# Output weights by casting transfers, caches and states through one compact buffer, reordered sample units and a halved last block in an eight-core trunk kernel

### Which function is being tuned?

```python
hn = rmsnorm(h, g_mix);  proj = hn @ w_in                 # 1024 -> 3072
hA, bA, cA, zA, vB, zB = split(proj)                      # 512 columns each
u = cA * hA;  uu = concat([conv_hist, u])                 # history: 2 rows
yA = bA * (uu[0:T]*w0 + uu[1:1+T]*w1 + uu[2:2+T]*w2 + b) * silu(zA)
vv = concat([pool_hist, vB])                              # history: 15 rows
pooled[g] = trailing_sum(vv, 2**(g+1)) / count - vB       # 4 groups of 128 channels
yB = (pooled[g] @ pool_w[g]) * pool_scale * silu(zB)
h = h + concat([yA, yB]) @ w_out
h = h + (p @ w_ple) * sigmoid(rmsnorm(h, g_ple) @ w_gate)
y = rmsnorm(h, g_final);  states: uu[-2:], vv[-15:]
```

### What was edited?

- The output weights no longer pass a staging view: GpSimd issues eight transfers that read float32 and write bf16 straight into `woutb`, in its unit 2.
- The eight cache loads become one load of `caches` (128 x 272) into a buffer `cch`; GpSimd copies from it to the histories. The sample states are copied to `cch` by GpSimd and leave in one store; the prompt states likewise.
- The sample tile's `u` and `v` lie in `wpb` and `pT[1]` instead of `wgb`. The ten gate and ple tiles are staged in eight views instead of four.
- In the sample units, transposes, pooled product and conversions stand at other places in the orders of the engines, and the gate weights are converted in units 5 to 8.
- The last block's gate and ple products, sum, square and final scale go by halves of 512 columns, the sum and the scale on VectorE, and its store by two halves. In the last units the transposes of a block stand ahead of the ple products of the one before.

```diff
-    cconvT = din("cconvT", [128, 4, 4, 2])
-    cpoolT = din("cpoolT", [128, 4, 4, 15])
+    caches = din("caches", [128, 272])
...
-    sconv_p = dout("sconv_p", [128, 4, 2])
-    spool_p = dout("spool_p", [128, 4, 15])
-    sconv_s = dout("sconv_s", [128, 4, 4, 2])
-    spool_s = dout("spool_s", [128, 4, 4, 15])
+    state_p = dout("state_p", [128, 68])
+    state_s = dout("state_s", [128, 272])
...
-        SUV = wgb[:, 5:8, :].bitcast(F32).rearrange("p k n -> p (k n)")
-        US = [SUV[:, c * 136:(c + 1) * 136].rearrange("p (s t) -> p s t", s=4) for c in range(4)]
-        VS = [SUV[:, 544 + g * 192:544 + (g + 1) * 192].rearrange("p (s t) -> p s t", s=4) for g in range(4)]
+        SUV = wpb[:, :, :].bitcast(F32).rearrange("p k n -> p (k n)")
+        SU3 = pT[1][:, :, :].bitcast(F32).rearrange("p k n -> p (k n)")
+        US = [SU3[:, c * 136:(c + 1) * 136].rearrange("p (s t) -> p s t", s=4) for c in range(3)]
+        US += [SUV[:, 768:904].rearrange("p (s t) -> p s t", s=4)]
+        VS = [SUV[:, g * 192:(g + 1) * 192].rearrange("p (s t) -> p s t", s=4) for g in range(4)]
+
+        cch = sb("cch", [128, 272], F32)
+        cu = cch[:, 0:32].rearrange("p (c s t) -> p c s t", c=4, s=4)
+        cv = cch[:, 32:272].rearrange("p (g s t) -> p g s t", g=4, s=4)
+        cup = cch[:, 0:8].rearrange("p (c t) -> p c t", c=4)
+        cvp = cch[:, 8:68].rearrange("p (g t) -> p g t", g=4)
...
-        first += [("in", c, s) for c in range(1, 4) for s in range(6)] + [("out", k) for k in range(8)]
+        first += [("in", c, s) for c in range(1, 4) for s in range(6)]
         rest = [("gate", k) for k in range(8)] + [("ple", k) for k in range(2)]
-        rest_views = [V_XO + 1, V_XO + 2, V_XO + 3, V_GFIN]
+        rest_views = [V_XO + 1, V_XO + 2, V_XO + 3, V_YT[0], V_YT[1], V_TH, V_GFIN, V_PIN, V_XO + 1, V_XO + 2]
         stages = first + rest
         view_of = {w: n % NV for n, w in enumerate(first)}
-        view_of.update({w: rest_views[n % 4] for n, w in enumerate(rest)})
+        view_of.update({w: rest_views[n] for n, w in enumerate(rest)})
...
                 e.wait_ge(v_m, 4 * i + 4)
                 if q == 0:
-                    for k in range(8):
-                        wait_converted(e, ("out", k))
+                    e.wait_ge(d_wo, 16 * 8)
...
                         n_transposes(tr_at[n])
                 elif n in w_at:
                     wout(w_at[n])
-                if n in g_at:
+                if n == NALL - 1:
+                    e.wait_ge(v_oT, o_on_pe(RL + 1))
+                    for hf in range(2):
+                        gate_half(RL, hf)
+                        ple_half(RL, hf)
+                elif n in g_at:
                     gate(g_at[n])
+                    if n > NU:
+                        o_transposes(w_at[n])
                     ple(g_at[n])
                 if 8 <= n <= NU:
                     pool_mm(n - 1)
                 if 1 <= n < NU:
                     for r in (2, 3):
                         proj(take("A", n, r), winA, c, r, src, T, pe_a)
-                if 1 <= n < 8:
+                if 1 <= n < 4:
                     pool_mm(n - 1)
                 if n < NU:
                     if n in w_at:
@@ -545,9 +573,13 @@
                         wait_converted(e, ("in", c, 4))
                         wait_converted(e, ("in", c, 5))
                         proj(take("hB", n), winB, c, 0, hnTh, HALO, pe_hB)
+                    if 4 <= n < 8:
+                        n_transposes(tr_at[n])
                     proj(take("B", n, 0), winB, c, 0, src, T, pe_b)
                     proj(take("B", n, 1), winB, c, 1, src, T, pe_b)
-                if n in w_at and not o_by_dma(w_at[n]):
+                if 4 <= n < 8:
+                    pool_mm(n - 1)
+                if n <= NU and n in w_at and not o_by_dma(w_at[n]):
                     o_transposes(w_at[n])
...
+            def square3_half(hf):
+
+                x = xo[:, RL % NXO, hf * 512:(hf + 1) * 512]
+                e.wait_ge(v_addl, hf + 1)
+                e.activation(out=hn[RL % 2][:, hf * 512:(hf + 1) * 512], in_=x, func=AF.Square,
+                             accum_out=st3[:, RL + hf:RL + hf + 1]).then_inc(a_sq3, 1)
...
+            for n in range(4, NS_DONE):
+                u_copy(n)
+                square1(norm_at[n])
+                conv0(n)
+                silu_a(n)
+                v_copy(n)
+                scale1(norm_at[n])
+                if n >= 5:
+                    convert_gate(2 * (n - 5) + 1)
+                silu_b(n)
...
+            square3(RL - 1)
+            e.wait_ge(g_p2, RL + 1)
+            e.wait_ge(a_sq3, RL)
+            for hf in range(2):
+                tanh_half(RL, hf)
+            for hf in range(2):
+                square3_half(hf)
...
+            def gate_add_last(hf):
+                x = xo[:, RL % NXO, hf * 512:(hf + 1) * 512]
+                t = th[:, hf * 512:(hf + 1) * 512]
+                e.wait_ge(a_th, 2 * RL + hf + 1)
+                e.wait_ge(pe_p, 2 * RL + hf + 1)
+                e.scalar_tensor_tensor(out=t, in0=t, scalar=1.0, in1=bank("P", RL, hf)[:, :], op0=ALU.add,
+                                       op1=ALU.mult).then_inc(v_gp, 1)
+                e.wait_ge(v_gp, 2 * RL + hf + 1)
+                e.tensor_tensor(out=x, in0=x, in1=t, op=ALU.add).then_inc(v_addl, 1)
+
+            def final_half(hf):
+                x = xo[:, RL % NXO, hf * 512:(hf + 1) * 512]
+                e.scalar_tensor_tensor(out=x, in0=x, scalar=st3[:, RL:RL + 1], in1=gfin[:, hf * 512:(hf + 1) * 512],
+                                       op0=ALU.mult, op1=ALU.mult).then_inc(v_fin, 1)
...
+            for n in range(4, NS_DONE):
+                u_mul(n)
+                stat1(norm_at[n])
+                taps(n)
+                b_mul(n)
+                copy_hnT(tr_at[n])
+                pooled(n - 1)
+                if n >= 5:
+                    convert_gate(2 * (n - 5))
+                if gof(n) < 2:
+                    window_sum(n)
+                mix_b(n - 1)
...
+            copy_hbT(RL)
+            gate_add_last(0)
+            gate_add_last(1)
+            stat3(RL - 1)
+            final(RL - 1)
+            a0, a1 = st3[:, RL:RL + 1], st3[:, RL + 1:RL + 2]
+            e.wait_ge(a_sq3, RL + 1)
+            e.tensor_scalar(out=a0, in0=a0, scalar1=1.0 / D, scalar2=EPS, op0=ALU.mult, op1=ALU.add).then_inc(v_s3a, 1)
+            e.wait_ge(a_sq3, RL + 2)
+            e.wait_ge(v_s3a, 1)
+            e.scalar_tensor_tensor(out=a0, in0=a1, scalar=1.0 / D, in1=a0, op0=ALU.mult, op1=ALU.add).then_inc(v_s3, 1)
+            e.wait_ge(g_p3, RL + 1)
+            for hf in range(2):
+                final_half(hf)
...
+            def state_of(n):
+
+                c, g = n % 4, gof(n)
+                e.wait_ge(d_states, 16)
+                e.wait_ge(v_u, n + 1)
+                e.tensor_copy(out=cup[:, c, :], in_=UP[c][:, 0, 512:514]).then_inc(g_st, 1)
+                e.wait_ge(a_v, n + 1)
+                e.tensor_copy(out=cvp[:, g, :], in_=VP[g][:, 0, 513:528]).then_inc(g_st, 1)
...
+            e.wait_ge(d_cch, 16)
+            for c in range(4):
+                e.tensor_copy(out=US[c][:, :, 0:2], in_=cu[:, c, :, :]).then_inc(g_cch, 1)
+                e.tensor_copy(out=VS[c][:, :, 1:16], in_=cv[:, c, :, :]).then_inc(g_cch, 1)
...
-                if n == 3:
-                    for k in range(4):
-                        convert(("out", k), woutb[:, k, :])
+                if n == 2:
+
+                    e.wait_ge(a_sq1, 4)
+                    e.wait_ge(a_hsq, 1)
+                    wait_landed(e, ("in", 3, 0))
+                    for k in range(8):
+                        e.dma_start(out=woutb[:, k, :], in_=w_out[k * 128:(k + 1) * 128, :]).then_inc(d_wo, 16)
+                if n == NS_DONE:
+                    e.wait_ge(g_cch, 8)
+                    e.wait_ge(v_u, n)
+                    e.wait_ge(a_v, n)
+                    for c in range(4):
+                        e.tensor_copy(out=cu[:, c, :, :], in_=US[c][:, :, 32:34]).then_inc(g_st, 1)
+                        e.tensor_copy(out=cv[:, c, :, :], in_=VS[c][:, :, 33:48]).then_inc(g_st, 1)
+                if n > 4 * LAST:
+                    state_of(n - 1)
...
+                if r == RL:
+                    for hf in range(2):
+                        e.wait_ge(v_fin, RL + hf + 1)
+                        e.dma_start(out=yp[row:row + 128, hf * 512:(hf + 1) * 512],
+                                    in_=xo[:, r % NXO, hf * 512:(hf + 1) * 512]).then_inc(d_y[r % NXO], 16)
+                    return
...
-            def states(n):
-                i, c = n // 4, n % 4
-                T_ = dims(i)[1]
-                g = gof(n)
-                if i == LAST:
-                    e.wait_ge(v_u, n + 1)
-                    e.dma_start(out=sconv_p[:, c, :], in_=UP[c][:, 0, T_:T_ + 2]).then_inc(d_statep, 16)
-                    e.wait_ge(a_v, n + 1)
```

(91 more changed lines are left out.)

185 lines of the change are left out of this document (106 added, 79 removed).

### What did one profiled run look like?

The page is one execution under the profiler, slowest core; times in us unless marked ns, Lnnn a source line. Parts: engine busy times, 40 slices in busy tenths (PEclk is TensorE's granted clock), DMA queues, the critical chain, the costliest instruction groups (busy, mean ns, idle before and its releaser), DMA issues.

```text
span 705.8 us, 11092 instructions; the slowest of 8 cores (696.6 to 705.8 us)
## 1 busy us (share of the span) xinstructions
PE 635.1 (90%) x3208; PEld 296.3 (42%) x3208; DVE 336.9 (48%) x586; ACT 351.7 (50%) x588; POOL 266.0 (38%) x307
## 2 busy tenths in 40 slices
PE   1878767369999999999999999999999999999992
PEld 1334553124444444444444444444444444444441
DVE  3355652144544454545554455445454554454553
ACT  4356442325555555555555555555555444444452
POOL 2042420315336533453335432643254325423443
PEclk9999998689999999999999999999999999999997
DMA  8899556986433643454434344534453322231122
GB/s 251 204 337 317 176 177 48 61 190 253 122 114 76 164 101 110 119 150 111 108 108 141 119 119 120 150 121 120 119 120 90 90 75 84 75 105 61 61 94 86
DMA packets 82155, 92.55 MB, mean 131 GB/s; under 512 B 62112, under 2 KB 62880, under 8 KB 82096
## 3 DMA queue, kind: packets, MB, share of 16 engines
q1 hardware_dynamic: 32464, 79.51, 37.8%
q10 hardware_dynamic: 49632, 12.33, 10.4%
HBM read 62.02 MB, written 17.48 MB: 113 GB/s over the span
## 4 chain that ended last, share of the span: by engine, by line
PE 78%; DMA 11%; SPq 4%; issue 2%; DVE 2%; ACT 1%; POOL 1%; POOLq 0%; ACTq 0%; DVEq 0%
PE PB L410 42%; PE PB L481 16%; PE PB L466 15%; DMA xn<-xp 5%; PE PB L494 4%; DMA yT<-w_in 3%; DMA xo<-w_ple 2%; SPq L1141 1%; SPq L1174 1%; PE PB L454 1%; POOL xo L1048 1%; ACT winA L671 1%; SPq L1173 0%; PE TR L429 0%; POOL st L997 0%
## 5 line engine op out<-in xcount | busy, mean ns | idle before, releaser
L410 PE MATMUL PB<-hnT,winA 128*128 128x512 bf16 x992 | 230.8, 387 | 7.8 <-ACT winA L671 7.8
L997 POOL TENSOR_TENSOR st<-st,nh 128x1 f32<-128x1 f32 x99 | 57.2, 577 | 281.4 <-DVE st L752 147.8
L410 PEld LDWEIGHTS PB<-hnT,winA 128*128 128x128 bf16 x992 | 98.2, 99 | 128.8 <-issue 17.5
L481 PE MATMUL PB<-wgb,hbT 128*128 128x512 bf16 x528 | 121.3, 383 | 1.8 <-DVE hbT L777 1.4
L466 PE MATMUL PB<-woutb,yT 128*128 128x512 bf16 x512 | 115.7, 379 | 1.2 <-DVE yT L873 1.2
L410 PE MATMUL PB<-hnT,winB 128*128 128x512 bf16 x512 | 115.7, 379 | 0.0
L1048 POOL TENSOR_TENSOR xo<-xo,th 128x1024 f32<-128x1024 f32 x33 | 77.7, 2353 | 31.7 <-DVE th L791 31.7
L481 PEld LDWEIGHTS PB<-wgb,hbT 128*128 128x128 bf16 x528 | 51.9, 99 | 65.6 <-issue 4.9
L784 DVE TENSOR_TENSOR xo<-PB,xo 128x512 f32<-128x512 f32 x66 | 45.5, 691 | 63.7 <-PE PB L466 63.7
L466 PEld LDWEIGHTS PB<-woutb,yT 128*128 128x128 bf16 x512 | 49.9, 98 | 60.8 <-issue 1.4
L410 PEld LDWEIGHTS PB<-hnT,winB 128*128 128x128 bf16 x512 | 49.9, 98 | 59.4
(11 more groups left out here) (108 smaller groups left out, 587.4 us busy)
## 6 DMA issues: line engine op xcount, KB each, us to landing
xn<-xp SPq DMA_DIRECT2D x32, 512.0 KB, 6.0
xo<-xp SPq DMA_DIRECT2D x32, 512.0 KB, 3.5
yp<-xo SPq DMA_DIRECT2D x32, 512.0 KB, 2.9
xo<-w_in SPq DMA_DIRECT2D x9, 512.0 KB, 13.6
pin<-ppT SPq DMA_DIRECT2D x8, 512.0 KB, 5.9
yT<-w_in SPq DMA_DIRECT2D x6, 512.0 KB, 10.9
xo<-w_gate SPq DMA_DIRECT2D x6, 512.0 KB, 11.4
th<-w_in SPq DMA_DIRECT2D x3, 512.0 KB, 11.8
```

The source lines that it names most:

```text
L410: mm = e.matmul(dst[:, 0:n], lhsT=wts[:, c, k, r * 128:(r + 1) * 128], rhs=src[:, k, 0:n], start=(k == 0), stop=(k == 7))
L481: mm = e.matmul(b[:, :], lhsT=hbT[:, k, :], rhs=wgb[:, k, hf * 512:(hf + 1) * 512], start=(k == 0), stop=(k == 7))
L997: e.tensor_tensor(out=col, in0=col, in1=nh[:, :], op=ALU.pow).then_inc(done, 1)
```

### How fast was the old version?

| | before |
|---|---|
| median of 3 runs | 707.24 us (706.38 to 711.35) |
| profiled execution, its own time | 707.29 us |
| its span (slowest core) | 705.8 us |
| spans of the 8 cores | 696.6 to 705.8 us |
| mean granted clock of the cores | 0.966 to 0.975 |
| TensorE matmuls busy | 635.1 us (90%) |
| VectorE, ScalarE, GpSimd busy | 336.9, 351.7, 266.0 us |
| HBM read, written | 62.02, 17.48 MB |

### What happened to the run time?

The kernel now needs 5.2% less time.

| | before | changed |
|---|---|---|
| median | 707.66 us | 671.76 us |
| ratio | | 0.948 (95%: 0.944 to 0.953) |
| span of the profiled execution | 705.8 us | 670.0 us |
| mean granted clock of the cores | 0.966 to 0.975 | 0.989 to 0.991 |
| DMA packets under 512 B | 62112 | 52704 |

The change takes 36 us off; the forecast was 673 us, 34 us less than before. The 35.8 us between the two profiled spans lie as follows. A stretch begins with the unit's first projection on TensorE, the tail with the last output product (680.27 us before, 645.66 us after).

A forecast was written before the change was run, and what follows sets the result against it. Steady units were taken as bound by TensorE, busy throughout, and unchanged; the middle was held by the DMA queue. 707.2 - 4.5 (front) - 27 (middle) - 4 (tail) = 671.7, plus 1 to 2: 673 us, range 663 to 686.

The forecast's parts named there:

- this stall: Units 4 to 9: DMA queue stuck in small sample state stores, with a block load of 20.07 us in TensorE's chain.
- one sum of 27 us: Units 4 to 9: 89 us falls to 62, as states leave in one store and gate tiles get own views.
- 1.5 us in the tail: Tail: transposes placed ahead of the last products save about 1.5 us.
- The middle's estimate: Units 4 to 9: sample units, unit 8 and unit 9 sum to 58 us, plus 4, so 62.
- 4 for cold clock and late loads: Units 4 to 9: 4 us added to the 58 us of work for cold clock and late loads.
- The front: Before unit 4: compact cache load gives about 6 us, output weights cost 1 to 2; net 4.5 less.
- 6 us to the cache loads: Front: eight cache loads hold the DMA queue from 12.12 to 24.64 us; one compact load gives back about 6.
- The charge for competition: Front: 1 to 2 us lost as GpSimd issues output weights while the last input weights are in flight.
- GpSimd's issuing: Shared bandwidth and GpSimd's issuing ahead of its small powers may cost another 1 to 2 us.
- the way to 715 us: Units 2, 3 and 8: GpSimd stalls issuing, casting transfers crawl, 715 us; slower by over 1% given 0.02.
- The tail: After the last output product: earlier transposes and work by halves together take 4 us less.
- the 2.5 us for halves: Tail: halves replace GpSimd's whole-block sum of 2.35 us and shorten square and scale, about 2.5 us less.

### Why was the prediction right, and where its parts were off?

**The main cause.** The largest part of the 36 us is the removal of the sample tile's small transfers. The kernel before stored the sample states in eight transfers of 4 and 30 KB made of pieces of 8 to 60 bytes. With these (and the like cache loads) put back into the changed kernel, it took 690.9 us, where the changed kernel with its output weights staged again, which is as fast as the changed one, took 671.5 on the same chip; with one compact buffer alone in the kernel before, it took 686.9 us instead of 705.35. From both sides that is 18 to 19 us, half of the gain. The forecast named this stall and put it on the path, and was right. In the kernel before one issue of such a store held the DMA queue for 7.32 us, and the gate weights behind the stores were issued at 135.38 us:

```profile
123.26 7.32 SPq L1158 DMA_DIRECT2D sconv_s<-wgb  x1
```

With the small transfers put back into the changed kernel, in a stretch of 16 us with the small stores the DMA engines were fully busy and moved 5 GB/s, while TensorE stood for 15.6 us at one wait. The Trainium skill, "DMA: Bandwidth & Descriptors", section "Specifications", gives 512 bytes as the least piece for full rate; the trace agrees, with 5 GB/s in pieces of 8 to 60 bytes against 398 to 421 GB/s in single slices of the changed kernel with the one store and two 512 KB loads.

**The second cause: a queue in program order whose next load waits for a staging view.** Some 8 us, with the rest of the change in place. The forecast said that the gate stages waited behind the stores and got views of their own, and counted both into one sum of 27 us. The sum was good (29.5 us measured from unit 4 to unit 10), its parts were not told apart. With the output weights staged again the kernel took 671.5 us, with the gate staging of before 673.0, with both 679.8, against 671.8 of the changed kernel. Either change takes the block load of unit 7 out from behind a load without a free view, so either could have been left out. The casting transfers, named first in the change, brought nothing that the runs resolve once the rest stood, and 5.5 us alone in the kernel before.

**The third cause, which the forecast did not price: the orders of the engines in units 0 to 9.** Two of the kernels tried differ only in these orders and in the last block; both have the compact buffer, the casting transfers and the gate staging of before. With the orders and the last block of before it took 684.35 us (0.966 of before), with those of the change 673.03 (0.952): 11.3 us by the medians, from two chips, 9.8 by the ratios. Unit 4 starts at 72.40 instead of 76.88 us, and units 8 and 9 take 38.91 instead of 43.59. In the traces the first two gate weights are converted before unit 8 begins instead of 2.7 and 4.3 us behind its start, so that the block load behind them is issued 1.1 instead of 6.0 us after it. Some 1.3 us of the whole are the last block's. The forecast's only entry for an order was 1.5 us in the tail. With the output weights still staged the same exchange gave 1.3 us in units 4 to 9 (69.91 to 68.66): the orders pay when the queue is free. Causes that depend on each other in this way must not be added up.

**The middle's estimate.** Sample units 25 us (22.9 measured), unit 8 14.5 (17.5), unit 9 18.4 (19.2), 4 for cold clock and late loads: 62 against 59.6. Of the 3 us that unit 8 was over, some 1.8 are its first product (5.30 us for 16 matmuls against 3.45), at a mean granted clock of 0.67 after 4 us in which TensorE was busy for 1.69, and 0.80 a wait for VectorE; the 4 us set aside covered this. The sample units, sized right, took 24.83 us with the compact buffer alone, 24.27 with the casting transfers alone and 22.94 with both in the kernel before with its old orders, against 24.85 before; with the output weights staged again in the changed kernel they took 25.71. So buffer and casting together give these 1.9 us, and the new orders are not needed for them.

**The front: right size, wrong reason.** The forecast gave 6 us to the cache loads, because the DMA queue was held from 12.1 to 24.6 us by their issues, and took off 1 to 2 for competition. Measured: 6.1 us. But with the cache loads put back unit 4 started only 1.4 us later, and with the compact load alone in the kernel before 1.7 us earlier. What held the queue was not the cache loads alone: in the changed kernel the two issues behind the cache load hold it for 9.71 us, and the following weights are issued at 22.62 instead of 25.71 us. That the loads ahead had filled it is the likely reason, not a shown one. With the compact load alone unit 1 started at 34.85 instead of 38.96 us, and more than half of these 4.1 us was given back by unit 4, above all at unit 2, where TensorE then waited 4.37 us, for ScalarE had a scaling that waits for GpSimd ahead of the conversions. The step that failed is the reading of a long issue as the cost of its own transfer, and the reordering on ScalarE, which the diff shows, was not priced at all: with the scaling ahead of the conversions again (and the tail undone) unit 4 started 2.9 us later. The charge for competition was not needed: with the output weights in the queue again unit 4 started at 73.07 us, with the casting transfers at 73.16.

**GpSimd's issuing.** The forecast charged 1 to 2 us for it and named a stall of GpSimd as the way to 715 us. It did hold GpSimd, but for 4.54 us only; the row of the changed kernel's timeline is

```profile
62.26 4.54 POOL L1176 DMA_DIRECT2D woutb<-w_out  x8 [5.29 <-issue]
```

The product of unit 2 behind it on GpSimd came at 66.78 us. TensorE ran on through unit 3 (61.98 to 73.16 us), but the chain that ended last passes here on its way to TensorE's wait of 2.37 us in unit 4:

```profile
65.71 1.09 POOL woutb L1176 x2
66.80 1.30 POOL yT L1114
68.24 0.83 ACT tA L680
```

The transfers landed a median of 14.7 us after their issue, long before the first output product at 106.20 us. With the weights converted by GpSimd and VectorE instead, that wait was 2.94 us, and the whole time the same. So the 1 to 2 us charged for the issuing may be real, but the work that it replaced cost about as much.

**The tail: 1.2 us, not 4.** With the last units as before in the changed kernel the tail took 1.4 us more. Two steps of the forecast failed. First, 1.5 us were booked for transposes ahead of the last small products. The copy of the transposed block on VectorE still stands behind the gating of the block before, and that gating waits for the small products, which now come 0.45 us later. From the last output product to the last gate product the kernel before took 9.74 us (680.27 to 690.01), the changed one 10.19 (645.66 to 655.85): a loss. Second, the 2.5 us for halves looked at the last block alone. The block before it is still whole, and its chain runs beside:

```profile
655.14 2.35 POOL L1148 TENSOR_TENSOR xo<-xo,th 128x1024 f32<-128x1024 f32 x1 [1.52 <-DVE th L846]
655.85 1.89 PE L488 MATMUL PB<-wgb,hbT 128*128 128x512 bf16 x8 [1.81 <-DVE hbT L832]
...
657.58 1.06 ACT L649 ACTIVATE th<-xo 128x1024 f32<-128x1024 f32 x1 [3.84 <-POOL xo L1148]
658.88 0.69 ACT L661 ACTIVATE th<-PB,st 128x512 f32<-128x512 f32 x1
...
663.24 0.19 ACT L656 ACTIVATION_READ_ACCUMULATOR hn<-xo 128x1 f32 x1
663.48 1.28 DVE L869 SCALAR_TENSOR_TENSOR xo<-xo,st,gfin_sb 128x1024 f32<-128x1024 f32 x1 [0.81 <-POOL st L1088]
664.68 0.14 DVE L1076 TENSOR_SCALAR st<-st 128x1 f32<-128x1 f32 x1
```

(timeline of the changed kernel; start us, us, engine, line, operation, idle before). The first half's tanh starts at 658.88 us, though its product ended at 657.74: it waits for the square of the block before (657.58), which waits for GpSimd's whole-block sum. And VectorE scales the block before (663.48, 1.28 us) while the last block's squares are done at 663.43 and its small sum waits until 664.68. About 1.1 and 1.2 us of what the halves freed were taken back so. An order without these two was not tried.

**What stays open.** From unit 10 to the last output product the changed kernel took 1.0 us more (512.86 against 511.90). The kernel with front order and tail undone took 512.22. No run isolates this. Nor is it known which of the new orders, on TensorE, VectorE or ScalarE, brings the gain in units 8 and 9, and how much of the front's 4.5 us is more than the 2.9 us of the one order undone there.

### What carries over to other kernels?

Look at the DMA share beside the GB/s: a full share at a few GB/s was the mark of small pieces here, and the work that waited for them or stood behind them paid; gather them in one buffer by an engine with idle time and move them once. In a queue issued in program order, ask of each load that waits for a buffer what stands behind it; two remedies for one jam don't add, so price a change of several parts by undoing parts singly and together, and give a new order of work a price of its own. When the last block is cut finer, look whether the block before it becomes the chain, as it did here.

### What did the runs show of the hardware?

Small strided pieces cost far more than their bytes: in the 28 us from 108 us on of the kernel with small transfers put back, 4512 packets, 4256 of them under 512 bytes, had a share of 116.5% of 16 engines; by that share, 28 x 16 x 1.165 / 4512, a packet took an engine about 116 ns, an estimate. A long issue on the DMA queue need not be the price of the transfer issued: a single cache load was 6.49 us in issue in the kernel before, the one compact load 0.78 us, and the two weight loads behind it 9.71 us, where two of the same size took 0.98 us in the kernel before. The eight casting transfers of 512 KB read and 256 KB written took GpSimd 4.54 us to issue, and landed at a median of 14.7 us beside the other loads.
